# Two of eight expert blocks as dense matmuls over the whole expert table, with gate matrices made on chip, and three convolutions as diagonal matmuls

### What is the reference?

```python
def conformer_conv(h, ...):
    a, g = jnp.split(h @ pw1_w + pw1_b, 2, axis=-1)
    z = a * jax.nn.sigmoid(g)
    z = depthwise_conv(z, dw_w) + dw_b          # 31 taps along the tokens
    z = jax.nn.silu(layer_norm(z, ln_g, ln_b))
    return z @ pw2_w + pw2_b

def block(xb):                                  # PEER, 128 tokens at a time
    q = (xb @ wq).reshape(n, 8, 2, 128)
    s = jnp.einsum('nhpd,hpkd->nhpk', q, keys)  # two lists of 128 keys per head
    v1, i1 = lax.top_k(s[:, :, 0], 16)
    v2, i2 = lax.top_k(s[:, :, 1], 16)
    cand = v1[..., :, None] + v2[..., None, :]
    cidx = i1[..., :, None] * 128 + i2[..., None, :]
    top_s, pos = lax.top_k(cand, 16)
    idx = jnp.take_along_axis(cidx, pos, axis=-1)
    g = jax.nn.softmax(top_s, axis=-1)
    act = jax.nn.gelu(jnp.einsum('nhkd,nd->nhk', w_down[idx], xb), approximate=False)
    return jnp.einsum('nhk,nhkd->nd', g * act, w_up[idx])
# x = x + g1 * conformer_conv(modulate(x)); x = x + g2 * peer(modulate(x))
```

### What does the change do?

Blocks 2 and 3 of layer two are no longer gathered. For all 256 tokens of the two blocks together the kernel goes through the whole table in 128 groups of 128 experts: SyncE streams a group's down weights and up weights (512 KB each) through six buffers; TensorE forms the scores (8 matmuls with 256 columns), ScalarE takes gelu, VectorE multiplies by the gates, and TensorE adds the group's product with the up weights (4 matmuls with 512 columns) to sums that stay in PSUM. The gate matrix (token by 128 by 128 keys, zero where an expert was not chosen) is made on chip: for each token and each half of the first key list one matmul of a one-hot matrix made by GpSimd with a weighted one-hot matrix made by VectorE; 256 of these matmuls stand beside block 1, 256 between the first dense groups. The convolutions of blocks 1, 2 and 3 become one stage beside block 0: for each of 8 channel groups, 31 matmuls of a diagonal matrix of taps (made by VectorE, four taps at a time) with 384 columns. Their norms and projections, the choice of experts of block 1 and the first part of that of block 2 stand beside block 0 as well, the rest beside block 1.

The diff, cut to its core (order of the work, buffers, SyncE, GpSimd, ScalarE, VectorE, TensorE, layout):

```diff
+TAP_SETS = [(lo, min(lo + 4, TAPS)) for lo in range(0, TAPS, 4)]
+WIDE_GROUPS = KD * len(TAP_SETS)
+WIDE_LEAD = 4
+WIDE_RING = 6
...
+PAIR = 2 * P
+HOT_HALF = N_KEYS // 2
+HOT_TOKENS = 4
+HOT_BATCHES = PAIR // HOT_TOKENS
+HOT_FILL = 4
+HOT_LEAD = 2
+HOT_A, HOT_B = 3, 4
+DENSE_LEAD = 2
+DENSE = [item for g in range(N_KEYS + DENSE_LEAD) for item in (
+    [("down", g)] if g < N_KEYS else []) + ([("up", g - DENSE_LEAD)] if g >= DENSE_LEAD else [])]
+DENSE_AT = {item: n for n, item in enumerate(DENSE)}
+STREAM = 6
+GATED = 4
...
-    def pointwise_and_odd(pair, b):
+    def pointwise_and_wide(pair):
         stages = pointwise(pair)
         row = p.gate_row(1, G2)
-        conv = p.conv(b)
-        both = written(stages | {"v": conv}, POINTWISE_WITH_CONV, SHARED)
-        return both + alone(row) + alone(conv, PAD) + alone(p.project(b, "odd")) + ffn_prep(1, b)
+        wide = p.wide(1, NB)
+        order = written(stages, POINTWISE, SHARED) + alone(row) + alone(wide)
+        for b in range(1, NB):
+            order += alone(p.smooth(wide, b)) + alone(p.project(b, "odd", wide=True))
+        return order + ffn_prep(1, 1)
+    def dense_prep(layer, b, side):
+        return alone(p.norm(("x", b), None, ("dense", side), (layer, SH2))), p.select(layer, b, side=side)
+    def second_layer_begins():
+        order = pointwise_and_wide(2)
+        norm, select = dense_prep(1, 2, 0)
+        left.append(select)
+        return order + norm + alone(select)[:EARLY]
+    def pair_prepared():
+        order = alone(left[0], EARLY) + alone(p.slots(left[0]))
+        norm, select = dense_prep(1, 3, 1)
+        return order + norm + alone(select) + alone(p.slots(select)) + alone(p.plant(0))
+    left = []
...
-    p.beside(1, 0, [lambda: pointwise_and_odd(2, 1)])
-    p.beside(1, 1, [lambda: odd(2)])
-    p.beside(1, 2, [lambda: odd(3)])
-    p.beside(1, 3, [])
+    p.beside(1, 0, [second_layer_begins], whole=False)
+    p.beside(1, 1, [pair_prepared])
+    dense, plant = p.dense(1, 2), p.plant(1)
+    planted = 0
+    for n, (what, g) in enumerate(DENSE):
+        p.order.append((dense, n))
+        if what == "down" and g >= DENSE_LEAD:
+            for _ in range(2):
+                if planted < len(plant.cost):
+                    p.order.append((plant, planted))
+                    planted += 1
+    p.run(p.settle(dense))
...
+        first_gates = [weights[:].rearrange("p a k n -> p (a k n)"), arena[:]]
+        gates = [[held.rearrange("p (t n) -> p t n", n=HOT_HALF) for held in first_gates],
+                 [store[:, i * 8192:(i + 1) * 8192].rearrange("p (t n) -> p t n", n=HOT_HALF) for i in range(2)]]
+        stream = [kept[:, i * D:(i + 1) * D] for i in range(STREAM)]
+        gated_acts = [h2[:, 1, i * PAIR:(i + 1) * PAIR] for i in range(GATED)]
...
+            sp.wait_ge(S["slots_ready"], n_slots)
+            for n, (what, g) in enumerate(DENSE):
+                if n >= STREAM:
+                    sp.wait_ge(dense_done, n - STREAM + 1)
+                rows_up = A["experts"][N_EXPERTS + g * N_KEYS:N_EXPERTS + (g + 1) * N_KEYS, D:2 * D]
+                sp.dma_start(stream[n % STREAM], A["dense_down"][g] if what == "down" else rows_up).then_inc(stream_landed[n % STREAM], 16)
...
+            def plant(s, n):
+                if n >= HOT_BATCHES:
+                    return
+                batch = s.which * HOT_BATCHES + n
+                if batch == 0:
+                    pool.wait_ge(params, 16 * N_PARAMS)
+                    pool.wait_ge(first_stored, 16)
+                    pool.wait_ge(S["slots_ready"], s.slots)
+                if batch >= HOT_B:
+                    pool.wait_ge(hot_used, HOT_TOKENS * (batch - HOT_B + 1))
+                for i in range(HOT_TOKENS):
+                    t = n * HOT_TOKENS + i
+                    pool.tensor_scalar(hot_b[batch % HOT_B][:, i, :], iota[:], chosen_t[:, 1, t:t + 1], None,
+                                       ALU.is_equal).then_inc(hot_b_made, 1)
...
+            def plant(s):
+                for n in range(len(s.cost)):
+                    m, part = divmod(n - HOT_LEAD - 1, HOT_FILL)
+                    if n > HOT_LEAD and part == HOT_FILL - 1:
+                        batch = s.which * HOT_BATCHES + n - HOT_LEAD - 1
+                        t, tokens = s.tile[m], HOT_FILL * HOT_TOKENS
+                        side, first = divmod(m * tokens, P)
+                        act.wait_ge(hot_used, HOT_TOKENS * (batch + 1))
+                        step(act.activation(gates[s.which][side][:, first:first + tokens, :],
+                                            tile_ap(t, 1024).rearrange("p (t n) -> p t n", n=HOT_HALF), ACT.Copy))
+                        act.sem_inc(free[t.bank], 1)
+                        act.sem_inc(planted, 1)
+                    yield
+            def dense(s):
+                for what, g in DENSE:
+                    if what == "down":
+                        if g == 0:
+                            act.wait_ge(S["x_updated"], s.x)
+                        act.wait_ge(dense_done, max(DENSE_AT["down", g], DENSE_AT.get(("up", g - GATED), 0)) + 1)
+                        act.activation(gated_acts[g % GATED], psum[:, s.scores.bank, g % 2 * COLS:g % 2 * COLS + PAIR],
+                                       ACT.Gelu).then_inc(dense_act, 1)
+                    yield
...
+            def plant(s):
+                for n in range(len(s.cost)):
+                    if n < HOT_BATCHES:
+                        batch = s.which * HOT_BATCHES + n
+                        if batch == 0:
+                            dve.wait_ge(S["slots_ready"], s.slots)
+                        if batch >= HOT_A:
+                            dve.wait_ge(hot_used, HOT_TOKENS * (batch - HOT_A + 1))
+                        for i in range(HOT_TOKENS):
+                            t = n * HOT_TOKENS + i
+                            dve.tensor_scalar(hot_a[batch % HOT_A][:, i, :], iota[:, s.which * HOT_HALF:(s.which + 1) * HOT_HALF],
+                                              chosen_t[:, 0, t:t + 1], chosen_t[:, 2, t:t + 1],
+                                              ALU.is_equal, ALU.mult).then_inc(hot_a_made, 1)
+                    yield
+            def dense(s):
+                for what, g in DENSE:
+                    if what == "down":
+                        half, i = divmod(g, HOT_HALF)
+                        if i == 0:
+                            dve.wait_ge(planted, (half + 1) * HOT_BATCHES // HOT_FILL)
+                        dve.wait_ge(dense_act, g + 1)
+                        for side in range(2):
+                            part = gated_acts[g % GATED][:, side * P:(side + 1) * P]
+                            dve.tensor_tensor(part, part, gates[half][side][:, :, i], ALU.mult).then_inc(dense_gated, 1)
+                    yield
+            def close(s):
+                dve.wait_ge(dense_done, len(DENSE))
+                dve.wait_ge(S["row_ready"], s.rows)
+                for side in range(2):
+                    product = ring[:, side, 0:D]
+                    step(dve.tensor_tensor(product, tile_ap(s.sums[side], D), g2_row[:], ALU.mult))
+                    signal("x_updated", dve.tensor_tensor(x[:, s.b + side, :], x[:, s.b + side, :], product, ALU.add))
+                yield
+            def wide(s):
+                for i in range(WIDE_GROUPS + WIDE_LEAD):
+                    if i < WIDE_GROUPS:
+                        k, (lo, hi) = i // len(TAP_SETS), TAP_SETS[i % len(TAP_SETS)]
+                        n = hi - lo
+                        if i >= WIDE_RING:
+                            dve.wait_ge(diags_used, i - WIDE_RING + 1)
+                        dve.tensor_tensor(wide_diag[:, i % WIDE_RING, 0:n, :], ident[:, None, :].to_broadcast([P, n, P]),
+                                          taps[:, k, lo:hi, None].to_broadcast([P, n, P]), ALU.mult).then_inc(diags_made, 1)
+                    yield
...
+            def plant(s):
+                for n in range(len(s.cost)):
+                    if HOT_LEAD <= n < HOT_LEAD + HOT_BATCHES:
+                        batch = s.which * HOT_BATCHES + n - HOT_LEAD
+                        m, part = divmod(n - HOT_LEAD, HOT_FILL)
+                        t = s.tile[m]
+                        if s.which and n == HOT_LEAD:
+                            pe.wait_ge(sums_read, s.read_before)
+                        if part == 0:
+                            claim(t)
+                        pe.wait_ge(hot_a_made, HOT_TOKENS * (batch + 1))
+                        pe.wait_ge(hot_b_made, HOT_TOKENS * (batch + 1))
+                        for i in range(HOT_TOKENS):
+                            at_col = (part * HOT_TOKENS + i) * HOT_HALF
+                            pe.matmul(psum[:, t.bank, at_col:at_col + HOT_HALF], hot_b[batch % HOT_B][:, i, :], hot_a[batch % HOT_A][:, i, :],
+                                      start=True, stop=True).then_inc(hot_used, 1)
+                    yield
```

(172 more changed lines are left out.)

142 lines of the change are left out of this document (100 added, 42 removed).

### What does the profiler show before the change?

How to read it: one execution, slowest core, us unless ns; L and a number is a source line. 1 busy time by engine, 2 the same in 40 slices (tenths; PEclk the granted TensorE clock), 3 DMA queues, 4 the chain that set the end, 5 groups by cost and what they waited for, 6 DMA issues and landing times.

```text
span 3226.1 us, 38561 instructions
## 1 busy us (share of the span) xinstructions
PE 2352.4 (73%) x13032; PEld 919.0 (28%) x13032; DVE 2215.5 (69%) x5652; ACT 1284.6 (40%) x3707; POOL 1194.8 (37%) x1076
## 2 busy tenths in 40 slices
PE   6997778576775878876685796956686667867776
PEld 2335225122341235431151251511143112511110
DVE  2325875866568655869849968599948996795444
ACT  3223463345434553533434534333343433443333
POOL 1102343433334342335433434335433453344332
PEclk9998789688887888887797796967688667966666
DMA  8778999999999999999999999999999999999998
GB/s 333 260 300 344 415 375 423 410 398 406 410 422 414 418 401 421 391 422 410 419 404 416 401 418 420 392 404 397 421 399 421 405 421 391 421 399 422 421 421 357
DMA packets 169766, 1286.05 MB, mean 399 GB/s; under 512 B 19552, under 2 KB 20448, under 8 KB 23392
## 3 DMA queue, kind: packets, MB, share of 16 engines
q0 software_dynamic: 154368, 1124.14, 85.4%
q1 hardware_dynamic: 15200, 159.45, 11.9%
HBM read 1281.42 MB, written 2.10 MB: 398 GB/s over the span
## 4 chain that ended last, share of the span: by engine, by line
DMA 33%; PE 31%; DVE 20%; ACT 8%; issue 7%; POOL 1%; DVEq 0%; SPq 0%; ACTq 0%; POOLq 0%
DMA ring<-in_experts,expert 32%; PE psum L1798 11%; DVE ring L1500 8%; PE psum L1564 7%; PE psum L1578 4%; PE psum L1744 4%; DVE arena L1391 2%; PE psum L1536 1%; PE psum L1595 1%; ACT shares_of L1128 1%; ACT diag L1129 1%; DVE arena L1419 1%; PE psum L1550 1%; ACT acts L1127 1%; ACT L1127 1%
## 5 line engine op out<-in xcount | busy, mean ns | idle before, releaser
L1798 PE MATMUL psum<-ring,diag 64*64 64x512 f32 x8192 | 1430.3, 805 | 746.7 <-ACT diag L1129 739.8
L852 POOL DMA_INDIRECT ring<-in_experts,expert x1024 | 1169.0, 1142 | 1807.0 <-PE psum L1798 1666.0
L1500 DVE CUSTOM_DVE_ANT_0 ring<-ring,h 128x1024 f32<-128x1024 f32 x1024 | 1230.9, 1223 | 530.3 <-DMA ring<-in_experts,expert 499.9
L1127 ACT ACTIVATE acts<-dots 128x1 f32<-128x1 f32 x1024 | 206.7, 202 | 1475.0 <-DVE dots L1500 1431.4
L1798 PEld LDWEIGHTS psum<-ring,diag 64*64 64x64 f32 x8192 | 286.4, 162 | 1719.5 <-ACT diag L1129 1519.6
L1129 ACT ACTIVATE diag<-ident_half,shares_of 128x64 f32<-128x64 f32 x1024 | 356.4, 348 | 33.3
L1128 ACT ACTIVATE shares_of<-acts,gate 128x1 f32<-128x1 f32 x1024 | 302.0, 295 | 33.3
L1391 DVE SCALAR_TENSOR_TENSOR arena<-kept,taps,arena 128x128 f32<-128x128 f32 x960 | 262.6, 345 | 0.1
L1578 PEld LDWEIGHTS psum<-arena,weights 128*128 128x128 f32 x2048 | 234.2, 192 | 48.9 <-issue 47.0
L1578 PE MATMUL psum<-arena,weights 128*128 128x128 f32 x2048 | 245.7, 278 | 0.1
L878 ACT ACTIVATE arena<-psum 128x512 f32<-128x512 f32 (+1 forms) x105 | 65.5, 624 | 206.0 <-PE psum L1578 119.6
(11 more groups left out here) (166 smaller groups left out, 1519.3 us busy)
## 6 DMA issues: line engine op xcount, KB each, us to landing
weights<-in_chunks SPq DMA_DIRECT2D x70, 2048.0 KB
ring<-in_chunks POOLq DMA_DIRECT2D x46, 1024.0 KB, 7.2
ring<-in_experts,expert POOLq DMA_INDIRECT x1024
arena<-in_chunks SPq DMA_DIRECT2D x10, 512.0 KB
x<-in_x SPq DMA_DIRECT2D x1, 2048.0 KB, 19.8
kept<-in_chunks POOLq DMA_DIRECT2D x2, 1024.0 KB, 19.9
out_x<-x SPq DMA_DIRECT2D x4, 512.0 KB
ring<-in_ctx SPq DMA_DIRECT2D x1, 1024.0 KB, 9.6
```

Source lines behind the costliest of these rows:

```text
L852: pool.indirect_dma_start(out=ring[:, k, :], out_offset=None, in_=table, in_offset=bass.IndirectOffsetOnAxis(ap=expert[:, s.b % 2, n:n + 1 ...
L1127: step(act.activation(acts[:, k:k + 1], dots[:, k:k + 1], ACT.Gelu))
L1500: dve.tensor_tensor_reduce(out=ring[:, k, 0:D], in0=ring[:, k, 0:D], in1=h2[:, s.b % 2, :], scale=1.0, scalar=0.0, op0=ALU.mult, op1=ALU.a ...
L1798: pe.matmul(ffn_out[rows_out, r * COLS:(r + 1) * COLS], diag[rows_in, k, :], ring[rows_in, k, D + n * COLS:D + (n + 1) * COLS], start=Fals ...
```

### What were the times without the change?

| what | value |
|---|---|
| time, median of 3 runs | 3227.9 us (3221.97 to 3231.93) |
| profiled execution, its span | 3226.1 us |
| TensorE busy | 2352.4 us (73%) |
| VectorE busy | 2215.5 us (69%) |
| ScalarE busy | 1284.6 us (40%) |
| GpSimd busy | 1194.8 us (37%) |
| DMA, mean over the span | 399 GB/s; 1286.05 MB moved, 1124.14 MB by the gathers' queue |
| chain that ended last | DMA 33%, TensorE 31%, VectorE 20%, ScalarE 8%, issue 7% |

### What happened to the run time?

Run time went up by 21.4%.

The kernel takes 3919.1 us (median of 4 runs, 3917.7 to 3920.8) against 3229.1 us before (median of 4 runs): 1.214 times, 95% interval 1.212 to 1.216. It is slower by 690 us, about 200 us more than forecast and outside the range.

What follows compares the result with a forecast made beforehand. The prediction took TensorE, assumed at clock 1.00, to bound block 0 and the dense stage, with block 1 staying at the gathers' pace. It summed 1811 + 527 + 353 + 1016 + 10 = 3717 us and predicted 3720 us, range 3590 to 3860.

Steps and rivals of the forecast that it cites:

- Direction and dense stage: Blocks 2 and 3 of layer two: TensorE sets the dense stage, about 1016 us in place of 706, +310; slower 0.97.
- the price of the two gathered blocks: Last two blocks of layer two before the change: 706 us at 353 us each, set by the gathers.
- the gate matmuls between the groups: Dense stage: 256 gate matmuls between the dense groups at 0.24 us each cost 61 us more.
- Block 0: First block of layer two: becomes bound by TensorE, 527 us instead of 353, +174.
- the gathers' matmuls: Term of block 0: an estimated 1.1 us a slot at full clock, 141 us in all.
- Block 1: Second block of layer two: stays at 353 us.
- ahead of layer two: Everything before layer two's blocks: enters the forecast sum at 1811 us.
- at the end: After the dense stage: 10 us for the end of the kernel.

### Why the time went up, and why the forecast fell short

The main cause, and the largest single part of the loss, is TensorE's float32 time in the dense stage. For two blocks it moves 4096 columns in each of 128 groups, 6.9 us a group at full clock, and the stage takes 980 us where the gathers of the two blocks took 671: 309 of the 690 us. It is shown by one change: with the same streams, gates and order but TensorE reading bfloat16 operands, the stage took 410 us and the kernel 3349 us, and TensorE then waited for the streams. The work put beside the two blocks that are still gathered cost more together, 250 us in block 0 and 136 in block 1: even with bfloat16 the kernel stayed 127 us above the kernel before, 3221 us on the same chip. The dense form moves half as many bytes for these two blocks (the gathers' queue moved 1124.14 - 855.69 = 268 MB less, the streams' queue 293.74 - 159.45 = 134 MB more), but TensorE, which had slack beside them, became the engine that sets the pace. The Trainium skill, "FP8 and Floating Point Precision", section TensorE Precision Notes, says that true FP32 takes four passes through the array. The runs agree as far as they go, with a factor of 3.2: a 512-column matmul took 474.6/512 = 0.927 us in float32 and 147.8/512 = 0.289 us in bfloat16, the latter with TensorE held back by the DMA.

Step by step:

- *Direction and dense stage: right.* The forecast priced a dense group from float32 matmuls of 256 and 512 columns elsewhere in the kernel at 7.46 us, and the stage at 1016 us; it measured 980. It took 706 us as the price of the two gathered blocks, a mean over four; they had cost 671. The two misses, 36 and 35 us, cancel in the difference, which is luck. Inside the stage two more offset: a group took 6.9 us, an estimated 67 us less over 128 groups (651.2 us held 2254/24 = 93.9 groups), while the gate matmuls between the groups (those that build the gate matrix) cost an estimated 94 us and not 61.
- *Block 0: mis-sized, 527 us forecast, 635 measured.* The forecast added up TensorE's work beside this block and took the sum for its time. The sum was right: TensorE is busy for 299.4 + 94.4 + 137.6 = 531.4 us, and of its terms only the gathers' matmuls were well off, 165 us in place of 141. What it left out are 104 us in which TensorE idles, nearly all after the diagonal convolution. In the last 211 us of the block it idles for 73 us; for 61 of them the gathers' matmuls wait for ScalarE's diagonals, and ScalarE waits for VectorE's dot products, which stand between the selections (the choice of experts) in VectorE's queue. VectorE is busy for 168.8 us there, against 119.8 of the first 304 us: the stretch that fills TensorE and the one that loads VectorE follow each other and hardly overlap. No run put the selections beside the convolution, so what that would give back is not shown. With the three convolutions moved but blocks 2 and 3 gathered as before, block 0 took 566 us, so the convolutions and their projections cost 181 us over the 385.5 of before; the remaining 69 us are, by subtraction, the norm and the first part of the choice of experts of block 2. With three quarters of the diagonal matmuls left out block 0 fell by 107 us, so these matmuls are, it seems, most of the 181. The split of the rest between projections and waits was not tried.
- *Block 1: the step that failed.* It was forecast to stay at the gathers' pace, 353 us; it took 492. The forecast put a price on the 256 gate matmuls between the dense groups; the 256 beside this block, and GpSimd's one-hot matrices for them, it put at nothing. Two limits lie close together. In GpSimd's queue four one-hot matrices (3.57 us, in every other round 2.42 us) stand ahead of a gather's issue (1.0 us): with the one-hot matrices left out the block fell by 54 us, to 438. Then TensorE is full: 1.99 us of gather matmuls and 1.97 us of gate matmuls fill a slot of 3.81 us, at a granted clock of 0.50. With three of four gate matmuls left out as well the block fell by 68 us more, to 370. The forecast assumed that a busy TensorE gets full clock; beside block 1 it did not. Between the dense groups, in a stretch at clock 0.95, four gate matmuls took 1.00 to 1.10 us; in the first 304 us of block 0, at 0.98, the gather matmuls of 484/8 = 60.5 slots took 68.04 us, 1.12 us a slot. At these clocks a slot would need an estimated 2.2 us of TensorE, less than the 356/128 = 2.8 us of a gathered slot before. No run gave this stretch the full clock, so that this would have saved it is argued and not shown.
- *Where the sum went:* 3717 forecast, -5 ahead of layer two, +108 in block 0, +139 in block 1, -36 in the dense stage, -7 at the end gives the 3916 us of the profiled span.
- *Taking the convolutions off VectorE gave little back.* With them on TensorE and all blocks gathered the kernel took 3376 us against 3221 on the same chip, 154 more: blocks 1 and 2 gained 14 and 16 us, since their gathers already ran at 409 to 412 GB/s, and at 418 to 421 GB/s then.

### What carries over to other kernels?

Trading gathers for dense float32 matmuls trades bytes for TensorE columns: price both for the stage itself, here an estimated 2.5 us of streams (1.05 MB at 421 GB/s) against 6.9 us of columns a group, and see which is longer before building it; with TensorE reading bfloat16 halves of the same tiles the stage took 410 instead of 980 us. A sum of one engine's work is the stage's time only if the other engines' heavy stretches lie under it: price each stretch by the engine that fills it. Small helper work in a queue that also issues the gathers delays every gather behind it, here by 54 us in one block, so count what stands ahead of each issue.

### What did the runs show of the hardware?

- Here TensorE was full, by the profile, and still had the lower clock. Beside block 1, with the one-hots left out, TensorE was busy for 57.0 to 59.7 of each 60 us, with gather and gate matmuls in turn, and the granted clock was 0.50 (1.2 GHz) throughout; after the last gate matmul, busy for 649.9 of 651.2 us with the dense groups, it was 1.00 (2.4 GHz). That the profile shows an engine as busy does not tell its clock. The Trainium skill, "TensorE: Matmul & The Clock Gate", section What's actually happening, has the same two levels, with the lower as the default that activity lifts; the rows agree on the levels, and here a TensorE that the profile calls busy was not lifted.
- GpSimd's 128x128 one-hot took 115.3 us for 195 instructions, 0.59 us each, between the dense groups (2950 to 3190 us). Beside block 1, from 2640 to 2880 us, four of them took 3.2 to 3.6 us (3.57 in most, 0.89 each) in about half of the rounds and 2.3 to 2.4 us in the others. Every one of the long rounds overlaps a whole dot product of VectorE (1.21 us), every short one 0.25 us of one or less, while VectorE's own one-hots overlap the short ones for up to 2.2 us; so the difference goes with the dot product and is about as long. Two rounds (start, duration, engine, line; other instructions left out); the next dot product starts at 2710.29 us, 0.24 us before the second ends:

```profile
2703.35 3.56 POOL L1019 TENSOR_SCALAR g_row<-iota,h 128x128 f32<-128x128 f32 x4
...
2705.32 1.21 DVE L1806 CUSTOM_DVE_ANT_0 ring<-ring,h 128x1024 f32<-128x1024 f32 x1
...
2708.11 2.42 POOL L1019 TENSOR_SCALAR x<-iota,h 128x128 f32<-128x128 f32 x4
```

The Trainium skill, "GPSIMD Engine Reference", section Key points, says that GpSimd shares its SBUF interfaces with VectorE and contends with some of its instructions, those with two SBUF inputs among them. The trace agrees, as the dot product reads two tiles (ring and h) there; no run took the dot products away.
